# Adding the attention bias on VectorE during score eviction, with the transposed-probability copy on ScalarE

**Profiler page.** The page is one execution under the profiler, slowest core; times in us unless marked ns, Lnnn a source line. Parts: engine busy times, 40 slices in busy tenths (PEclk is TensorE's granted clock), DMA queues, the critical chain, the costliest instruction groups (busy, mean ns, idle before and its releaser), DMA issues.

```text
span 1430.9 us, 22012 instructions; the slowest of 8 cores (1427.5 to 1430.9 us)
## 1 busy us (share of the span) xinstructions
PE 1384.1 (97%) x8533; PEld 806.6 (56%) x8602; DVE 658.9 (46%) x1015; ACT 319.6 (22%) x586; POOL 121.5 (8%) x195
## 2 busy tenths in 40 slices
PE   4999999999999999999999999999999999999995
PEld 3566666666566655554455555445555445555475
DVE  3645666764633344443234444224443323444366
ACT  4533444452322311110001111001111001111221
POOL 1100000000010000000000000000000000100342
PEclk9999999999999999999999999999999999999997
DMA  9963333333766454443336443426444343940023
GB/s 227 219 104 55 59 60 53 52 60 61 220 153 99 76 105 78 75 74 60 70 66 103 78 78 64 75 47 115 74 75 76 68 80 61 172 82 16 0 89 148
DMA packets 34502, 126.16 MB, mean 88 GB/s; under 512 B 3936, under 2 KB 4064, under 8 KB 32352
## 3 DMA queue, kind: packets, MB, share of 16 engines
q0 software_dynamic: 23360, 97.30, 40.5%
q1 hardware_dynamic: 11040, 27.44, 5.6%
HBM read 213.63 MB, written 8.39 MB: 155 GB/s over the span
## 4 chain that ended last, share of the span: by engine, by line
PE 90%; DVE 3%; issue 2%; ACT 2%; DMA 2%; POOL 0%; SPq 0%; DVEq 0%; ACTq 0%; POOLq 0%
PE ps L616 22%; PE ps L636 21%; PE ps L656 16%; PE ps L490 14%; PE ps L552 8%; PE ps L691 3%; DMA arena<-xA 2%; DVE arena L1076 1%; PE ps L463 1%; PE ps L454 1%; PE ps L525 1%; PE ps L540 1%; PE ps L509 1%; PE ps L511 1%; PE ps L546 0%
## 5 line engine op out<-in xcount | busy, mean ns | idle before, releaser
L616 PE MATMUL ps<-arena 128*128 128x342 bf16 x2112 | 317.4, 308 | 0.0
L636 PE MATMUL ps<-arena 128*128 128x512 bf16 x1364 | 306.0, 381 | 2.4
L616 PEld LDWEIGHTS ps<-arena 128*128 128x128 bf16 x2112 | 206.0, 98 | 110.3
L490 PE MATMUL ps<-arena 128*128 128x342 bf16 (+1 forms) x1536 | 238.6, 310 | 0.9 <-ACT arena L735 0.9
L636 PEld LDWEIGHTS ps<-arena 128*128 128x128 bf16 x1408 | 138.0, 98 | 164.4 <-issue 0.2
L656 PE MATMUL ps<-arena 128*128 128x512 bf16 x1035 | 227.3, 379 | 1.1
L846 ACT ACTIVATE arena<-arena 128x1024 f32<-128x1024 f32 x44 | 54.6, 1241 | 606.7 <-DVE arena L1048 606.7
L490 PEld LDWEIGHTS ps<-arena 128*128 128x128 bf16 x1536 | 146.4, 98 | 69.6 <-issue 1.1
L656 PEld LDWEIGHTS ps<-arena 128*128 128x128 bf16 x1056 | 103.3, 98 | 124.7
L1048 DVE TENSOR_TENSOR arena<-ps,arena 128x1026 f32<-128x1026 f32 x44 | 54.0, 1227 | 207.7 <-PE ps L616 207.5
L1071 DVE TENSOR_TENSOR arena<-ps,arena 128x512 f32<-128x512 f32 x96 | 66.4, 692 | 156.5 <-PE ps L656 151.3
(11 more groups left out here) (98 smaller groups left out, 915.9 us busy)
## 6 DMA issues: line engine op xcount, KB each, us to landing
arena<-w_gate POOLq DMA_DIRECT2D x44, 512.0 KB, 5.1
arena<-w_up POOLq DMA_DIRECT2D x44, 512.0 KB, 5.1
arena<-w_down POOLq DMA_DIRECT2D x16, 1408.0 KB, 11.6
arena<-w_in POOLq DMA_DIRECT2D x32, 512.0 KB, 5.2
arena<-xT SPq DMA_DIRECT2D x16, 513.0 KB, 17.4
arena<-w_out POOLq DMA_DIRECT2D x16, 512.0 KB, 6.1
arena<-xB SPq DMA_DIRECT2D x16, 321.0 KB, 10.7
arena<-xA SPq DMA_DIRECT2D x16, 320.0 KB, 19.2
```

The costliest lines, as they stand in the source:

```text
L490: ins = e.matmul(ps[:, bk * 512:bk * 512 + n], lhsT=m.wob[:, (b + 4) % 8, kc, :], rhs=m.h1T[:, kc, c0:c0 + n], start=(kc == 0), stop=(kc = ...
L616: ins = e.matmul(ps[:, (GATE_BANK + k) * 512:(GATE_BANK + k) * 512 + SEG], lhsT=m.gub[:, sl, kc, :], rhs=m.h2T[:, kc, SEG * k:SEG * (k + 1 ...
L636: ins = e.matmul(ps[:, off:off + w], lhsT=m.gub[:, sl, kc, :], rhs=m.h2T[:, kc, cc:cc + w], start=(kc == 0), stop=(kc == 15))
```

**Old kernel.**

- time, median of 3 runs: 1430.47 us (1430.3 to 1431.02)
- the profiled execution's own time: 1431.9 us
- its span on the slowest core: 1430.9 us (the 8 cores: 1427.5 to 1430.9)
- TensorE matmul busy: 1384.1 us, 97%
- VectorE busy / ScalarE busy: 658.9 us, 46% / 319.6 us, 22%
- share of TensorE in the chain that ended last: 90%
- minimum of the scores (L943), 72 times, median: 560 ns, plus 83 ns to read the accumulator
- copy of the transposes (L951), 72 times, median: 352 ns
- exponential (L762), 72 times, median: 581 ns, plus 193 ns to read the accumulator
- taking out the values (L770, L772), 72 times each, median: 358 and 275 ns
- bias matmuls (L511): 72, from 92.4 to 317.1 us
- granted TensorE clock, 100 to 460 us: 1.00 in every 40 us stretch

**Task.**

```python
scores = einsum(qb, kb) * HEAD_DIM ** -0.5            # 128 queries x 384 keys
bias = -slopes[:, :, None, None] * jnp.abs(rel)       # |rel| <= 128, else masked
scores = where(valid, scores + bias, NEG_INF)
probs = softmax(concatenate([scores, sink], -1))[..., :-1]
out = einsum(probs, vb)
```

**Modification.** The bias table is no longer multiplied in by an identity matmul. VectorE adds it as it reads the scores from PSUM into one of two new buffers in SBUF; the minimum, with the sink in a 385th column, and the exponential read that buffer. The copy of the transposed probabilities moves from VectorE to ScalarE, behind the exponential in each iteration. The scores' PSUM bank is now released by the addition instead of by the exponential.

```diff
--- before.py
+++ after.py
@@ -37,6 +37,8 @@
 VTOK = KT + 5632
 SQ = VTOK + 5632
 RSTDBC = SQ + 16416
+SBUF = RSTDBC + 5120
+assert SBUF + 3080 <= RSTDBC + 8208
 R1BC = RSTDBC + 8208
 assert R1BC + 5136 <= MIXT
 KRAW = SQ
@@ -177,6 +179,7 @@
         self.r1sq = cv(R1SQ, [1029], F32)
         self.junk = cv(JUNK, [385], BF16)
         self.pf = [cv(PBUF, [385], F32), cv(PBUF + 1540, [385], F32)]
+        self.sb = [cv(SBUF, [385], F32), cv(SBUF + 1540, [385], F32)]
         self.pn = [cv(PN + 768 * i, [384], BF16) for i in range(3)]
         self.pt = [cv(PT, [3, 128], BF16), cv(PT + 768, [3, 128], BF16)]
         self.biasT = cv(BIAST, [8, 384], BF16)
@@ -264,6 +267,7 @@
         self.seg_mm = s("seg_mm")
         self.seg_ev = s("seg_ev")
         self.s_mm = s("s_mm")
+        self.sadd = s("sadd")
         self.smin = s("smin")
         self.s_exp = s("s_exp")
         self.rcp = s("rcp")
@@ -499,17 +503,14 @@
             e.wait_ge(s.r1, 1)
             e.wait_ge(s.kn, 2)
             e.wait_ge(s.d_id, 16)
-            e.wait_ge(s.d_bt, 16)
             e.wait_ge(s.d_km, 16)
         if i == 1:
             e.wait_ge(s.seg_ev, 3 * (hq + 1))
         if n >= 2:
-            e.wait_ge(s.s_exp, n - 1)
+            e.wait_ge(s.sadd, n - 1)
         edge = {1: (0, 129), 2: (0, 1), 8: (257, 127), 9: (129, 129)}
-        e.matmul(ps[0:nq, bk * 512:bk * 512 + 384], lhsT=m.qT[:, hq, c0:c0 + nq], rhs=m.kT[:, hq // 4, k0:k0 + 384],
-                 start=True, stop=False)
-        ins = e.matmul(ps[0:nq, bk * 512:bk * 512 + 384], lhsT=m.ident[0:nq, 0:nq], rhs=m.biasT[0:nq, hq, :],
-                       start=False, stop=i not in edge)
+        ins = e.matmul(ps[0:nq, bk * 512:bk * 512 + 384], lhsT=m.qT[:, hq, c0:c0 + nq], rhs=m.kT[:, hq // 4, k0:k0 + 384],
+                       start=True, stop=i not in edge)
         if i in edge:
             o, w = edge[i]
             ins = e.matmul(ps[0:nq, bk * 512 + o:bk * 512 + o + w], lhsT=m.ones[0:1, 0:nq], rhs=m.kmask[0:1, k0 + o:k0 + o + w],
@@ -758,10 +759,16 @@
         e.wait_ge(s.smin, n + 1)
         if n >= 2:
             e.wait_ge(s.pn, n - 1)
-        src = ps[0:nq, (4 + n % 2) * 512:(4 + n % 2) * 512 + 385]
-        e.activation(out=m.pf[n % 2][0:nq, :], in_=src, func=AF.Exp, scale=-1.0,
+        e.activation(out=m.pf[n % 2][0:nq, :], in_=m.sb[n % 2][0:nq, :], func=AF.Exp, scale=-1.0,
                      bias=st[0:nq, ST_MIN + n % 3:ST_MIN + n % 3 + 1],
                      accum_out=st[0:nq, ST_DEN + n % 3:ST_DEN + n % 3 + 1]).then_inc(s.s_exp, 1)
+
+    def turned_out(n):
+        hq, i, nq = att(n)
+        e.wait_ge(s.t_mm, n + 1)
+        if n >= 2:
+            e.wait_ge(s.pv_mm, n - 1)
+        e.activation(out=m.pt[n % 2][:, :, 0:nq], in_=m.psb(6)[:, 0:3, 0:nq], func=AF.Copy).then_inc(s.ptc, 1)
 
     def values_out(n):
         hq, i, nq = att(n)
@@ -799,6 +806,8 @@
     for x in range(NSEG + 1):
         if 0 <= x - AO < NATT:
             exp_scores(x - AO)
+        if 0 <= x - AO - 3 < NATT:
+            turned_out(x - AO - 3)
         if 0 <= x - AO - 4 < NATT:
             values_out(x - AO - 4)
         if x == NATT + AO + 6:
@@ -930,25 +939,21 @@
     def score_min(n):
         hq, i, nq = att(n)
         c0 = (4 + n % 2) * 512
+        sb = m.sb[n % 2]
+        if n == 0:
+            e.wait_ge(s.d_bt, 16)
+            e.wait_ge(s.nsink, 1)
         e.wait_ge(s.s_mm, n + 1)
+        if n >= 2:
+            e.wait_ge(s.s_exp, n - 1)
         if i <= 2:
-            if n == 0:
-                e.wait_ge(s.nsink, 1)
-            e.tensor_copy(out=ps[:, c0 + 384:c0 + 385], in_=st[:, ST_NSINK + hq:ST_NSINK + hq + 1]).then_inc(s.sinkc, 1)
+            e.tensor_copy(out=sb[:, 384:385], in_=st[:, ST_NSINK + hq:ST_NSINK + hq + 1]).then_inc(s.sinkc, 1)
+        e.tensor_tensor(out=sb[0:nq, 0:384], in0=ps[0:nq, c0:c0 + 384], in1=m.biasT[0:nq, hq, :], op=ALU.add).then_inc(s.sadd, 1)
+        if i <= 2:
             e.wait_ge(s.sinkc, 2 * hq + i)
-        if n >= 1:
-            e.wait_ge(s.smin, n)
-        if n >= 3:
-            e.wait_ge(s.s_exp, n - 2)
-        e.tensor_scalar(out=m.junk[0:nq, :], in0=ps[0:nq, c0:c0 + 385], scalar1=1.0, scalar2=None, op0=ALU.mult, op1=ALU.min,
+        e.wait_ge(s.sadd, n + 1)
+        e.tensor_scalar(out=m.junk[0:nq, :], in0=sb[0:nq, :], scalar1=1.0, scalar2=None, op0=ALU.mult, op1=ALU.min,
                         accum_out=st[0:nq, ST_MIN + n % 3:ST_MIN + n % 3 + 1]).then_inc(s.smin, 1)
-
-    def turned_out(n):
-        hq, i, nq = att(n)
-        e.wait_ge(s.t_mm, n + 1)
-        if n >= 2:
-            e.wait_ge(s.pv_mm, n - 1)
-        e.tensor_copy(out=m.pt[n % 2][:, :, 0:nq], in_=m.psb(6)[:, 0:3, 0:nq]).then_inc(s.ptc, 1)
 
     def probabilities(n):
         hq, i, nq = att(n)
@@ -1002,8 +1007,6 @@
                 e.tensor_tensor(out=m.kT[:, g, 0:EXT], in0=m.kraw[:, g, :], in1=m.r1bc[:, 0:EXT], op=ALU.mult).then_inc(s.kn, 1)
         if 0 <= x - AO < NATT:
             score_min(x - AO)
-        if 0 <= x - AO - 3 < NATT:
-            turned_out(x - AO - 3)
         if 0 <= x - AO - 1 < NATT:
             probabilities(x - AO - 1)
         if conv and x < NSEG and ph == 6:
```

**Forecast.** The prediction took TensorE to be the bound, running matmuls nearly without a gap. Near +3 us in each of 6.3 groups made +20 us, the 16 iterations ahead about even: 1450 us, range 1434 to 1466.

**Effect.** Change in run time: +1.3%.

The changed kernel took 1448.08 and 1450.22 us in its undisturbed executions (two more, in which one die ran at a lower granted clock, are left out), against 1430.51 us before: ratio 1.0127, 95% interval 1.0111 to 1.0144. That is 18 us slower.

What follows compares the result with a forecast made beforehand.

Steps and rivals of the forecast that it cites:

- At most 11.5 us go with the matmuls: On TensorE, removing 72 bias matmuls, with neighbouring starts 0.16 us apart, saves at most 11.5 us.
- The addition costs about 0.52 us and 0.1 us until the minimum may read, the copy 0.45 us: Added to the chain on VectorE and ScalarE: together some 1.05 us, more than the plain iteration's 0.84 us slack.
- The longer chain enters twice at the taps, 2.1 us more: At the convolution's taps, without slack, the chain enters ahead of the middle tap and behind the first: about 2.1 us more.
- 1.5 to 2 us more in the two following iterations: In the two iterations after the taps, where ScalarE also squares and copies the convolution's output: another 1.5 to 2 us.
- Half of the excess counts in plain iterations, 0.6 us a group: Waits reach the chain again two iterations later, so half an excess counts, about 0.1 us; about 0.6 us in plain iterations.
- The sum per group: Each convolution group gains 4.2 to 4.7 us and saves 1.4 us: near +3 us in each of 6.3 groups.
- The 16 iterations ahead about even: The 16 iterations ahead of the convolution groups were expected to come out about even.
- TensorE would stay gapless and gain 10 us: Rival: lags overlap with unseen slack, TensorE stays gapless, most matmul time is kept, 1421 us; chance of faster 0.13.

**Why the prediction was right.**

The prediction was 1450 us, slower, in a range of 1434 to 1466 us; 1448.1 and 1450.2 us were measured. The mechanism was the one forecast. That the sum came within 2 us is in part luck: two of its terms were off in opposite directions, and the clock was not in it.

**The main cause.** The change takes 0.16 us per iteration off TensorE and makes the chain that feeds it longer: scores, addition, minimum, exponential, copy, transposes. At the convolution's taps this chain had no slack, because the middle tap stands behind it on ScalarE and the next unit's addition and minimum stand behind the first tap on VectorE. It is passed twice in a row there, and TensorE stood still for 2.0 to 2.1 us in each of six groups (of nine iterations), where before it was 0.33 us in most. Shown by moving the middle tap alone ahead of the exponential, with the same work on every engine: that wait vanished and the kernel fell from 1.0127 to 1.0027 of before, 14 of the 18 us. No run moved the middle tap in the kernel before; its own waits at the taps add up to 2.3 us, and how much that order would gain without the change is open.

**How the 18 us divide.** In the stretch from the first to the last of the 72 scores matmuls, 224.5 us before: with the bias matmul left out and nothing in its place it took 7.7 us less. With the bias added by VectorE and the copy still there, 17.4 us more than that. With the copy then on ScalarE, the change itself, 7.9 us more again. -7.7 + 17.4 + 7.9 = +17.7 us. Moving the copy alone, with the bias matmul kept, cost 4.3 us; it costs more on top of the addition, and 2.2 of its 7.9 us there fall in the 16 iterations ahead of the convolution, which have no tap (46.24 to 48.41 us), where moving it alone had cost nothing (48.28 us in both). That the slack is used up by then fits these numbers.

**"At most 11.5 us go with the matmuls": the size was right.** Starts lay 0.16 us apart, and without the bias matmul each iteration was 0.16 us shorter. The Trainium skill, page "TensorE: Matmul & The Clock Gate", section "Back-to-back issue gap", gives for a matmul by itself at full clock the columns divided by 2.4 GHz and 2.5 ns, by which 384 columns are an estimate of 162 ns; the trace agrees with 0.16 us. But only 7.7 us of it reached the time, even with nothing added.

**"The addition costs about 0.52 us and 0.1 us until the minimum may read, the copy 0.45 us": nearly right.** The addition took 0.549 us, the minimum started about 0.68 us after the addition's start, so 0.13 us behind its end, and the copy took 0.469 us. Reading SBUF in place of PSUM left the minimum at 556 ns (560 before) and made the exponential 616 ns (581 before). The Trainium skill, page "VectorE: DVE Perf Modes", section "The TRN2 errata", has a table by which ScalarE pays 52 cycles at 1.2 GHz more for a source in SBUF than for one in PSUM, an estimate of 43 ns, and VectorE 62 cycles at 0.96 GHz fewer, 65 ns. The exponential's 35 ns more agree roughly; the minimum's 4 ns less do not.

**"The longer chain enters twice at the taps, 2.1 us more": mechanism and size right.** TensorE's wait there went from 0.33 to 2.10 us, and the iteration (half clock aside) from 3.5 to 5.3 us although 0.16 us of matmul had gone from it: 2.0 us more. What waits is another instruction than forecast: not the values product, for the values, but the transposes ahead of it, for the copy.

**"1.5 to 2 us more in the two following iterations": too high.** The second iteration of a group took 4.1 to 4.25 us in three groups, against 3.25 us, so with the matmul that is gone 1.0 to 1.2 us more. In the two groups behind a fall of the clock it took 3.08 us, nothing more than the saving.

**"Half of the excess counts in plain iterations, 0.6 us a group": too low.** I looked at the values product, which waits for the values' eviction; the transposes, ahead of it, wait for the copy. In a plain iteration they started 0.38 us behind the scores, not 0.16, and the whole saving of the seven other iterations of a group, 1.1 us, was gone (21.9 to 22.3 us after, 22.0 before), where I had kept half.

**The sum per group.** Predicted +3 us; measured +2.4 to +3.4 us (31.4 to 32.1 us in place of 28.7 to 29.0). "The 16 iterations ahead about even": right, with 48.28 us before and 48.41 after.

**What was not in the prediction: the clock.** Behind three of the six waits of 2 us the granted clock fell from 1.00 to 0.50 and a segment took 3.8 to 4.2 in place of 2.5 us. Yet a group with the fall took only about 0.5 us more than one without (32.07 and 31.98 us against 31.51, 31.43 and 31.48): while TensorE is slow, ScalarE and VectorE catch up, and the wait of about 1 us two iterations later does not come. All eight cores show it: 22 groups with a fall took 31.75 to 32.09 us with a second iteration of 3.1 us, 18 without took 31.42 to 31.59 us with one of 4.1 to 4.4 us. Only behind the last wait, where the stretch ends before anything can be won back, does a fall count with its full 1.6 us. So of the 17.7 us on the slowest core the clock takes 2.7 us at most (0.6 + 0.5 + 1.6).

**The rivals.** That TensorE would stay gapless and gain 10 us was wrong in all runs: even without the added work, two waits came in most groups. That the amount of work on ScalarE is the cause is ruled out by the orders: with the copy ahead of the exponential the same work took 1.0068 of before, with the middle tap first 1.0027. What is left of the loss with the middle tap first, 0.27%, I have only read from its trace: 2.0 us in the stretch, with 0.86 us for the copy in the second iteration of most groups and the short waits in plain ones. The rest lies outside the stretch and has no cause shown.

**What to carry to other kernels.**

Work taken off the busiest engine is worth only what its feeders can keep up with: find the longest chain through the other engines between two of its instructions, at the place in the loop where long passes sit in the same queues, and look whether TensorE already waits there, if only for 0.3 us. If it does, what is added to that chain counts nearly in full, once for each time the chain is passed (2.0 us here for two passes of an addition and a copy, about 1.1 us a pass). If it does not, look at the order of the instructions all the same: a copy placed behind the exponential held the transposes for 0.22 us in each plain iteration and took back the 0.16 us that the change had saved. Before moving work, try the order of what stands in one engine's queue: a long pass whose input is ready early, put ahead of the chain, was worth 14 us here. And a kernel that waits in fewer but longer pieces can lose by the clock what it wins by the order: with copy and values ahead of the exponential each fall cost 1.66 us.

**What the runs showed of the hardware beyond what I expected.**

- The granted clock fell to half behind waits of 1.8 to 2.1 us, about 1 us after the matmuls had resumed, for 3 to 4 us. On the slowest cores: behind three of six waits of 2.0 to 2.1 us in the change, four of six of 2.0 us with the copy ahead of the exponential, and five of five of 1.8 us with copy and values ahead; behind one of six double waits of about 1.14 and 0.68 us with the addition alone. On all eight cores of each: 25 of 48, 24 of 48, 28 of 40 and 21 of 48. It fell in none of 48 groups behind waits of 0.85 us with the copy moved alone, and in none with the middle tap first, whose waits are 0.9 us at most. The same wait at the same place of the loop did it in some groups and on some cores and not in others.
- The price of such a fall depends on what follows. With the addition alone it was nothing (a group took 31.0 to 31.2 us with a fall, 30.9 to 31.1 without), in the change and with the copy ahead of the exponential about 0.5 us a group, since the feeders used the time to catch up, and 1.66 us with copy and values ahead (30.49 us against 28.83), where nothing else held TensorE.
